# Weight units in pairs of 2 MiB, and an earlier last gate chain, in a recurrent-and-MLP trunk on 8 cores

**Trace summary.** How to read it: one execution, slowest core, us unless ns; L and a number is a source line. 1 busy time by engine, 2 the same in 40 slices (tenths; PEclk the granted TensorE clock), 3 DMA queues, 4 the chain that set the end, 5 groups by cost and what they waited for, 6 DMA issues and landing times.

```text
span 1123.9 us, 11059 instructions; the slowest of 8 cores (1111.0 to 1123.9 us)
## 1 busy us (share of the span) xinstructions
PE 1003.6 (89%) x4312; PEld 588.9 (52%) x4312; DVE 809.2 (72%) x847; ACT 597.3 (53%) x542; POOL 4.7 (0%) x16
## 2 busy tenths in 40 slices
PE   4549799999999887999999999899898999998996
PEld 1116467767777544565555555554454445544542
DVE  2455388787889875989888877897667566766862
ACT  2131345535666548868666666684345434544631
POOL 0000000000000000000000000000000000000001
PEclk9858688889999988989999999999998888789999
DMA  9999997889999979999999999999999999999995
GB/s 288 342 343 337 342 344 254 279 288 322 339 337 339 338 275 329 341 346 339 341 343 343 336 347 337 341 346 341 339 341 343 339 343 345 336 343 341 342 345 190
DMA packets 53280, 369.38 MB, mean 329 GB/s; under 512 B 5836, under 2 KB 7788, under 8 KB 9196
## 3 DMA queue, kind: packets, MB, share of 16 engines
q1 hardware_dynamic: 52940, 368.41, 96.1%
q10 hardware_dynamic: 288, 0.26, 0.1%
HBM read 368.12 MB, written 0.52 MB: 328 GB/s over the span
## 4 chain that ended last, share of the span: by engine, by line
PE 25%; DMA 19%; DVE 11%; ACT 5%; issue 2%; DVEq 0%; ACTq 0%
DMA raw<-w_ua 12%; PE ps L576 8%; DVE w_lo L1141 8%; PE ps L578 7%; PE ps L577 7%; ACT w_hi L847 4%; DMA raw<-w_dn 2%; DMA raw<-w_pa 2%; DMA raw<-w_gb 2%; DMA raw<-w_ga 2%; PE ps L725 1%; PE ps L744 0%; DVE lo_f L1329 0%; DVE tap L1294 0%; ACT L967 0%
## 5 line engine op out<-in xcount | busy, mean ns | idle before, releaser
L1141 DVE TENSOR_TENSOR w_lo<-raw,w_hi 128x2048 fp32r<-128x2048 f32 (+1 forms) x209 | 466.8, 2248 | 99.7 <-ACT w_hi L847 99.3
L847 ACT ACTIVATE w_hi<-raw 128x2048 fp32r<-128x2048 f32 (+1 forms) x209 | 391.3, 1880 | 199.7 <-DMA raw<-w_ua 72.2
L577 PE MATMUL ps<-w_hi,h_hi 128*67 128x512 f32 (+2 forms) x704 | 288.3, 410 | 0.0
L578 PE MATMUL ps<-w_lo,h_hi 128*67 128x512 f32 (+2 forms) x704 | 288.2, 409 | 0.0
L576 PE MATMUL ps<-w_hi,h_hi 128*67 128x512 f32 (+1 forms) x480 | 200.0, 417 | 32.8 <-DVE w_lo L1141 32.4
L1155 DVE SCALAR_TENSOR_TENSOR acc<-raw,cact,acc 128x1024 f32<-128x1024 f32 x92 | 118.1, 1284 | 56.3 <-DMA raw<-ada_w 54.3
L578 PEld LDWEIGHTS ps<-w_lo,h_hi 128*67 128x67 f32 (+2 forms) x704 | 101.7, 145 | 70.1 <-issue 5.4
L577 PEld LDWEIGHTS ps<-w_hi,h_hi 128*67 128x67 f32 (+2 forms) x704 | 102.4, 145 | 62.5 <-issue 4.4
L576 PEld LDWEIGHTS ps<-w_hi,h_hi 128*67 128x67 f32 (+1 forms) x480 | 69.6, 145 | 95.2 <-DVE w_lo L1141 52.1
L582 PE MATMUL ps<-h_hi,w_lo 128*128 128x512 f32 x256 | 109.1, 426 | 7.5 <-DVE h_lo L1134 4.1
L576 PE MATMUL ps<-w_hi,h_lo 128*66 128x512 f32 (+1 forms) x224 | 92.3, 412 | 17.6 <-DVE w_lo L1141 17.5
(11 more groups left out here) (167 smaller groups left out, 792.0 us busy)
## 6 DMA issues: line engine op xcount, KB each, us to landing
raw<-ada_w SPq DMA_DIRECT2D x96, 1024.0 KB, 18.4
raw<-w_ua SPq DMA_DIRECT2D x44, 1024.0 KB, 18.9
raw<-w_ul SPq DMA_DIRECT2D x44, 1024.0 KB, 19.7
raw<-w_dn SPq DMA_DIRECT2D x43, 1024.0 KB, 19.3
raw<-w_x SPq DMA_DIRECT2D x16, 1024.0 KB, 16.4
raw<-w_gr SPq DMA_DIRECT2D x16, 1024.0 KB, 12.5
raw<-w_gb SPq DMA_DIRECT2D x16, 1024.0 KB, 15.7
raw<-w_ga SPq DMA_DIRECT2D x16, 1024.0 KB, 17.1
```

What stands on the lines that cost most here:

```text
L577: pe.matmul(out, a_hi, b_hi, start=False, stop=False)
L578: return pe.matmul(out, a_hi, b_lo, start=False, stop=stop)
L847: act.activation(hi, full, ACT.Copy).then_inc(hi_made, 1)
L1141: v.tensor_tensor(lo, full, hi.bitcast(F32), ALU.subtract).then_inc(lo_made, 1)
```

**Old kernel.**

- median of 3 runs: 1123.33 us (1119.58 to 1150.86)
- the profiled execution, its own time: 1125.75 us
- its span, slowest core (core 6): 1123.9 us
- spans of the other cores: 1111.0 to 1119.4 us
- granted TensorE clock, by core: 0.878 to 0.922 of full speed
- TensorE, VectorE, ScalarE busy: 89%, 72%, 53% of the span
- bytes moved by DMA: 369.38 MB, mean 329 GB/s
- DMA packets: 53280

**Reference program.**

```python
mod = silu(c) @ ada_w + ada_b                          # six vectors: shifts, scales, gates
h = rms_norm(x, norm_mix_g) * (1 + sc1) + sh1
x_rnn, g_rnn, x_pool, g_br = split(h @ w_in + b_in)
xr = causal_dwconv(x_rnn, conv_w, conv_b)
r, i = sigmoid(heads(xr, lru_wa) + lru_ba), sigmoid(heads(xr, lru_wx) + lru_bx)
log_a = 8 * r * log_sigmoid(lam)
ya = scan(exp(log_a), sqrt(-expm1(2 * log_a)) * (i * xr)) * gelu(g_rnn)
yb = multiscale_pool(x_pool, pool_w, pool_b, pool_scale)
x = x + gt1 * ((gate_a * (ya @ proj_a) + gate_b * (yb @ proj_b)) @ w_out)
h = rms_norm(x, norm_ffn_g) * (1 + sc2) + sh2
u_act, u_lin = split(causal_dwconv(h @ w_up, ffn_conv_w, ffn_conv_b))
out = rms_norm(x + gt2 * ((silu(u_act) * u_lin) @ w_down), final_g)
```

**Modification.** From the second `gr` chunk on, two neighbouring units of a chunk lie side by side in HBM, row by row, and come in one transfer of 2 MiB with rows of 16384 bytes. The ring there is four pairs of slots, eight slots in place of nine, and a pair's load waits for both slots. The last two groups of `dn` and the `pw` unit still come one by one; `pw` has a slot of its own. The splits and products stay one unit each, and both units of a pair wait for the one transfer. ScalarE copies the sixth head's kept columns and runs the gate chain of the last head before the first split of the second `gr` chunk, not behind its second one; VectorE's matching steps come earlier too.

```diff
+PAIRS = ((5, 6), (0, 1), (2, 3), (7, 8))
+POOL_W_SLOT = 4
...
+def single(key):
+
+    name, n, k = key
+    return key[:2] == ("gr", 0) or (name == "dn" and n >= GROUPS - 2) or name in ("ada", "x", "g", "pw")
...
-        if key[0] == "g":
+            turns["hi"] = 0
+        if late and key[0] != "pw":
+            second = key[1] - (GROUPS - 2) if key[0] == "dn" and single(key) else key[2] % 2
+            if not second:
+                pair = pick(PAIRS, "late")
+            slot = pair[second]
+        elif key[0] == "pw":
+            slot = POOL_W_SLOT
+        elif key[0] == "g":
             slot = G_SLOT
-        elif late:
-            slot = pick(range(LATE_HI), "late")
...
-        raw[key] = slot, loads[slot], last.get(slot)
+        if single(key):
+            loads[slot] += 1
+            raw[key] = slot, slot, loads[slot], (last.get(slot),)
+        elif key[2] % 2 == 0:
+            loads[slot] += 1
+            raw[key] = slot, slot, loads[slot], (last.get(slot), last.get(pair[1]))
+        else:
+            raw[key] = slot, pair[0], loads[pair[0]], ()
...
-        "gr": dram("w_gr", [NQ, 4, P, UNIT]),
+        "gr": dram("w_gr", [NQ, 2, P, 2 * UNIT]),
...
             def load(key):
-                slot, _, before = raw_at[key]
-                if before:
-                    sp.wait_ge(*used(before))
-                for j, half in enumerate(halves(key)):
-                    sp.dma_start(raw[:, slot, half], w_of[key[0]][key[1], key[2], :, half]).then_inc(loaded(key, j)[0], 16)
+                slot, _, _, befores = raw_at[key]
+                name, n, k = key
+                for before in befores:
+                    if before:
+                        sp.wait_ge(*used(before))
+                if single(key):
...
+                elif k % 2 == 0:
+                    sp.dma_start(raw[:, slot:slot + 2].rearrange("p a n -> p (a n)"), w_of[name][n, k // 2]
+                                 ).then_inc(loaded(key)[0], 16)
...
@@ ScalarE
             high(keys[3])
+            keep_rec(HEADS - 2)
+            lru_decay(HEADS - 1)
             for c in range(1, len(CH)):
...
                     if c == 1 and k == 1:
-                        keep_rec(HEADS - 2)
                         keep_sums(len(BLOCKS) - 1)
                         rows_out(before)
-                        lru_decay(HEADS - 1)
-                    if c == 1 and k == 3:
+                    if c == 1 and k == 2:
                         lru_square(HEADS - 1)
...
@@ VectorE
             weight_low(keys[3])
+            lru_input(HEADS - 1)
...
                     if c == 1 and k == 2:
-                        lru_input(HEADS - 1)
                         modulation(len(BLOCKS) - 1)
-                    if c == 2 and k == 0:
+                    if c == 1 and k == 3:
                         lru_var(HEADS - 1)
```

More of the change, by code:

```diff
@@ L165, in slots @@
     raw, hi, loads, last = {}, {}, [0] * SLOTS, {}
-    turns = {"ada": 0, "x": 0, "late": 0, "hi": 0}
+    turns, pair = {"ada": 0, "x": 0, "late": 0, "hi": 0}, None
     def pick(ring, name):
@@ L174, in slots @@
         if u == late_from:
-            turns["late"], turns["hi"] = turns["ada"] % len(ADA_SLOTS), 0
-        if key[0] == "g":
+            turns["hi"] = 0
[7 more added lines that the diff above has]
+        elif key[0] == "g":
             slot = G_SLOT
-        elif late:
-            slot = pick(range(LATE_HI), "late")
         elif key[0] == "ada":
@@ L183, in slots @@
             slot = pick(X_SLOTS, "x")
-        loads[slot] += 1
-        raw[key] = slot, loads[slot], last.get(slot)
+        if single(key):
[6 more added lines that the diff above has]
+            raw[key] = slot, pair[0], loads[pair[0]], ()
         if key[0] == "g":
@@ L223, in build @@
         "g": dram("w_lru", [HEADS, 1, P, UNIT // 2]),
-        "gr": dram("w_gr", [NQ, 4, P, UNIT]),
-        "xp": dram("w_xp", [NQ // 2, 4, P, UNIT]),
+        "gr": dram("w_gr", [NQ, 2, P, 2 * UNIT]),
+        "xp": dram("w_xp", [NQ // 2, 2, P, 2 * UNIT]),
         "pw": dram("w_pool", [1, 1, P, UNIT]),
[L227 to L234, removed]
+        "ga": dram("w_ga", [NQ, 2, P, 2 * UNIT]),
+        "gb": dram("w_gb", [NQ, 2, P, 2 * UNIT]),
+        "pa": dram("w_pa", [NQ, 2, P, 2 * UNIT]),
+        "pb": dram("w_pb", [NQ, 1, P, 2 * UNIT]),
+        "wo": dram("w_wo", [NQ, 2, P, 2 * UNIT]),
+        "ua": dram("w_ua", [GROUPS, 2, P, 2 * UNIT]),
+        "ul": dram("w_ul", [GROUPS, 2, P, 2 * UNIT]),
+        "dn": dram("w_dn", [GROUPS, 2, P, 2 * UNIT]),
     }
@@ L438, in loaded @@
         def loaded(key, j=0):
-            return (last_half_in, 16) if j else (raw_in[raw_at[key][0]], 16 * raw_at[key][1])
+            return (last_half_in, 16) if j else (raw_in[raw_at[key][1]], 16 * raw_at[key][2])
         def split_of(key):
-            slot, n = raw_at[key][0], w_of[key[0]].shape[3]
+            slot, n = raw_at[key][0], min(w_of[key[0]].shape[3], UNIT)
             hi = w_hi[:, hi_at[key][0] - LATE_HI]
@@ L452, in halves @@
         def halves(key):
-            n, parts = w_of[key[0]].shape[3], 2 if key == w_keys[-1] else 1
+            n, parts = min(w_of[key[0]].shape[3], UNIT), 2 if key == w_keys[-1] else 1
             return [slice(j * n // parts, (j + 1) * n // parts) for j in range(parts)]
@@ L503, in load @@
             def load(key):
-                slot, _, before = raw_at[key]
-                if before:
-                    sp.wait_ge(*used(before))
-                for j, half in enumerate(halves(key)):
-                    sp.dma_start(raw[:, slot, half], w_of[key[0]][key[1], key[2], :, half]).then_inc(loaded(key, j)[0], 16)
+                slot, _, _, befores = raw_at[key]
[4 more added lines that the diff above has]
+                if single(key):
+                    alone = w_of[name].shape[3] <= UNIT
+                    w = w_of[name][n, k] if alone else w_of[name][n, k // 2, :, k % 2 * UNIT:(k % 2 + 1) * UNIT]
+                    for j, half in enumerate(halves(key)):
+                        sp.dma_start(raw[:, slot, half], w[:, half]).then_inc(loaded(key, j)[0], 16)
+                elif k % 2 == 0:
+                    sp.dma_start(raw[:, slot:slot + 2].rearrange("p a n -> p (a n)"), w_of[name][n, k // 2]
+                                 ).then_inc(loaded(key)[0], 16)
             sp.dma_start(par[:], params).then_inc(params_in, 16)
@@ L1551, in blocks, with in_pairs @@
     return np.ascontiguousarray(w).reshape(n // width, k // (tiles * P), P, tiles * width)
+def in_pairs(w):
+    a, k, p, n = w.shape
+    return np.ascontiguousarray(w.reshape(a, k // 2, 2, p, n).transpose(0, 1, 3, 2, 4)).reshape(a, k // 2, p, 2 * n)
 def kernel(x, c, ada_w, ada_b, norm_mix_g, w_in, b_in, conv_w, conv_b, lru_wa, lru_ba, lru_wx, lru_bx, lru_lambda,
@@ L1576 @@
         "w_lru": np.ascontiguousarray(np.concatenate(heads, 2).reshape(HEADS, 1, P, UNIT // 2)),
-        "w_gr": blocks(w_in, slice(D, 2 * D), MC, QT),
-        "w_xp": blocks(w_in, slice(2 * D, gates_at), MC, QT),
+        "w_gr": in_pairs(blocks(w_in, slice(D, 2 * D), MC, QT)),
+        "w_xp": in_pairs(blocks(w_in, slice(2 * D, gates_at), MC, QT)),
         "w_pool": np.ascontiguousarray(pool_k.reshape(1, 1, P, UNIT)),
-        "w_ga": blocks(w_in, slice(gates_at, gates_at + D), MC, QT),
-        "w_gb": blocks(w_in, slice(gates_at + D, None), MC, QT),
-        "w_pa": blocks(np.asarray(proj_a)[0], slice(None), MC, QT),
-        "w_pb": blocks(np.asarray(proj_b)[0], slice(None), MC, QT),
-        "w_wo": blocks(np.asarray(w_out)[0], slice(None), MC, QT),
-        "w_ua": blocks(up, slice(0, D_FF), MC, QT),
-        "w_ul": blocks(up, slice(D_FF, None), MC, QT),
-        "w_dn": np.ascontiguousarray(down),
+        "w_ga": in_pairs(blocks(w_in, slice(gates_at, gates_at + D), MC, QT)),
+        "w_gb": in_pairs(blocks(w_in, slice(gates_at + D, None), MC, QT)),
+        "w_pa": in_pairs(blocks(np.asarray(proj_a)[0], slice(None), MC, QT)),
+        "w_pb": in_pairs(blocks(np.asarray(proj_b)[0], slice(None), MC, QT)),
+        "w_wo": in_pairs(blocks(np.asarray(w_out)[0], slice(None), MC, QT)),
+        "w_ua": in_pairs(blocks(up, slice(0, D_FF), MC, QT)),
+        "w_ul": in_pairs(blocks(up, slice(D_FF, None), MC, QT)),
+        "w_dn": in_pairs(down),
     }
```

**Forecast.** The prediction took the weight stream to bound the kernel, TensorE close behind. From 1123.3 us it took 2 us for longer packets and 3 us for the hole: 1118 us, 8 times in 10 between 1101 and 1134 us.

**Outcome.** Run time stayed within half a per cent, down by 0.36%.

The changed kernel took 1115.88 us (median of 19 runs, 1113.0 to 1150.7); the kernel before took 1122.69 us in as many runs beside them (1116.94 to 1164.0). The ratio is 0.9964, 95% interval 0.995 to 0.9977: faster by 0.36%, about 4 us. Runs in which one half of the chip was disturbed are left out of this ratio and of all that follow; the two medians still hold them.

The account below looks back on a forecast made before the run.

Parts of the forecast that it names:

- the forecast's 5 us: Whole kernel: 2 us for fewer and longer packets plus 3 us for the hole, taken from 1123.3 us.
- The stream bounds the kernel: From 500 us on: DMA engines busy for a share of 1.00 at 340 to 343 GB/s, TensorE close behind.
- Two us for longer rows: Paired weight loads: fewer and longer packets for the same bytes gain only about 2 us.
- Three of 5.4 us from the earlier gate chain: Hole from 410 to 425 us, DMA share 0.64: worth 5.4 us, of which 3 counted as won.
- The coarser ring keeps the stream fed, with 12.7 us left from issue to landing: Eight slots, 24.5 us cycle: 12.7 us stay for a transfer needing 6.1 us, about one pair ahead.
- The forecast's strongest way to the other side: At 30 stage borders, 1 us of empty queue each: 1148 us; chance of slower by over 2% was 0.11.

Follow-up runs that it names:

- a second kernel with long rows: The changed kernel with the last head's gate chain put back behind the second gelu chunk's second split; 1.0047 of the kernel before, mean core span 1112.4 us.
- a second one with short rows: The kernel before with only the last head's gate chain moved ahead, single units in nine slots; 1.0011 of the kernel before, mean core span 1109.1 us.

**Why the prediction was right, and which of its steps failed.**

The forecast was 1118 us, within 2% of the kernel before and a little faster; the time was 1115.88 us against 1122.69 for the kernel before in the same set, a ratio of 0.9964 (0.995 to 0.9977), about 4 us. That the forecast's 5 us come so near is in part luck: 3 of them stood for a step that brought nothing.

The main cause of the gain is that a full weight stream moves more bytes in the same time with rows of 16384 bytes in 2 MiB transfers. With everything else of the change kept and each pair brought as two transfers with rows of 8192 bytes, the mean core span was 1108.8 us against 1106.2 with the long rows, and the ratio to the kernel before was 1.0011 against 0.9989. So all of the gain went with the rows and transfers (the kernel before had 1108.7 us on that chip). In the full stretch from 760 to 1060 us the rates were 342 and 344 GB/s, DMA's share 1.00 in both; on the same chip a second kernel with long rows moved 343 to 346 and a second one with short rows 341 or 342. Length of the rows and size of the transfers changed together, and no run parts them. With rows of 4096 bytes, on a second chip, the cores moved 329 to 331 GB/s where they moved 341 to 344 with the long rows, and the kernel took 1.0147 of the time before.

**The stream bounds the kernel: right.** In the stretches of the profile from 500 to 700 and from 900 to 1000 us DMA's share stayed at 0.99 to 1.00, and what moved the rate moved the time. (The forecast took 1.00 from all its stretches; the first of them had 0.99.) The forecast also said that TensorE, busy for over 93% of such a stretch, stands close behind and bounds the gain. That bound was not reached: at 344 GB/s TensorE was busy for 267 of the 300 us from 760 on, 89%, and for 94% from 500 to 700 us. Of the three stretches that the forecast read, the last, from 900 to 1000 us, was at a granted clock of 0.80, where the changed kernel had 0.93 and was busy for 87% in place of 95%.

**Two us for longer rows: right in size, by luck.** It was a guess and no row backed it. The runs gave 2.6 us on one chip. By rates the gain should be larger: 216 units of 1.05 MB come in pairs, 226 MB, and 226 MB / 342 GB/s less 226 MB / 344 GB/s is 3.8 us. About 1 us goes back at the border to the MLP, from 680 to 760 us, where the cores moved a mean of 331 GB/s with long rows and 336 with short ones, and 0.8 us from 380 to 500 us, with 327.6 and 330.0.

**Three of 5.4 us from the earlier gate chain: wrong.** This is the step that failed. The forecast took a hole in the weight stream, at 410 to 425 us on the profiled core, and counted on the last head's gate chain, run earlier on ScalarE, to win back 3 of the 5.4 us. With the chain alone moved, nine single slots and rows of 8192 bytes, the kernel took 1.0011 (0.9998 to 1.0024) of the time before, and the hole was still there: a mean of 301 GB/s over the eight cores from about 388 to 416 us, against 298 before. The profile before had said so: in that execution the chain ran from 421.6 to 429.2 us, mostly behind the hole. The trace points to the order of the slots instead. The last two loads of the second `gr` chunk go into the slots of the last two units of the first, one of them the newest in the ring; the queue waited 18.1 us for TensorE to be done with them, and the `xp` loads behind, which then went out seven in 7.5 us, waited with them. With the ring of pairs, which asks for those two slots later, the rate from 388 to 416 us was 342 to 344 GB/s, with the chain moved or not. But the hole came back behind it: from about 416 to 443 us the kernels with nine single slots moved 338 to 340 GB/s, the changed one 306, and the one with pairs and the chain in its old place 242. That the order of the slots made the first hole is read from the queue's issues and from these kernels; no run changed the order alone.

The chain's real worth is another: it makes the pairs bearable. With the pairs kept and the chain put back the kernel took 1.0047 (1.003 to 1.0064), 6.2 us more in the mean core span than with the chain ahead. ScalarE's and VectorE's splits of a pair into high and low parts then sit behind the chain, TensorE gets these parts late, and both slots of a pair come free late: the low split waited up to 9.0 us at once for ScalarE, and the stream ran at 312 GB/s from 380 to 500 us against 328. So the two parts don't add up. Alone they are worth -0.4 us (the chain, within the noise) and -3.7 us (the pairs; minus is slower), together +2.5.

**The coarser ring keeps the stream fed, with 12.7 us left from issue to landing: right in the long stretches, not at the borders.** On the profiled slowest core the median for `w_ua` was 13.3 us, down from 18.9; for the other pairs it was 12.0 to 16.3 us. The forecast's strongest way to the other side said that the margin runs out at stage borders, thirty times by 1 us. It did run out, but at two of them: in the hole from 416 us on, and at the border to the MLP. There, from 680 to 760 us, the cores moved 341 GB/s with nine single slots, 336 with the ring of pairs and short rows and 331 with long rows, about 2 us in all. Core 1 of the changed kernel, then core 1 of the kernel with the chain alone, which has nine single slots:

```profile
720.00:730.00 10.00, 9.16 (x43) 5.30 (x42) 8.30 (x11) 9.21 (x7) 0.00 (x0) 1.00 0.76 231
```

```profile
720.00:730.00 10.00, 9.56 (x45) 5.55 (x44) 9.81 (x15) 7.84 (x7) 0.00 (x0) 1.00 1.00 339
```

The Trainium skill ("DMA: Bandwidth & Descriptors", section "Why small descriptors are slow (HBM only)") gives a fixed overhead of about 3 cycles for each packet; at the 850 MHz that its "Specifications" name this is 3.5 ns, an estimate. The traces agree roughly in one step and not in the other. By the mean rates of the full stretch on one chip a packet of 16384 bytes took 16384 / (344.3 / 16) = 761 ns and two of 8192 bytes 2 x 383.2 = 766 ns, so 5 ns for one packet more. On the other chip a packet of 16384 bytes took 766 ns at 342.4 GB/s and four of 4096 bytes 4 x 198.8 = 795 ns at 329.6 GB/s, so 10 ns for each of three packets more. By the fixed cost the rows of 4096 bytes would have lost a third of what they lost. In both steps the packets under 512 B, 16 for each transfer, rise with the others, and their time is in these figures.

What stays open: why the ratios of the same change differ (0.9964, then 0.9989 with 0.9979 to 1.0, and 0.9967 with 0.9944 to 0.999). The clock is not shown to be the reason: on the chip where the ratio was 0.9967 both kernels had the same clock within 0.002, as they had where it was 0.9989. For the first set only the profiled execution of the kernel before has its clocks on record, 0.878 to 0.922 by core. The slowest core sets the time, and the mean of the cores differs less, 2.5 and 3.0 us on the two chips where it was taken for both kernels.

**What to carry to other kernels.**

Where DMA's share is 1.00, look at the GB/s beside it and try longer rows in larger transfers: here 16384 bytes gave 0.6% more rate than 8192 on one chip and 3.9% more than 4096 on another. Compare on one chip: the changed kernel's own rate was 344.3 GB/s on one and 342.4 on the other. Count what the coarser buffers take back: pairs need both slots free, and each place where the compute engines pause should be looked at before the rate is believed. And before a hole is blamed on a piece of work, check that the work lies ahead of the hole in time, look which buffer the queue asks for next and who still holds it, and read the stretch behind it too, since a hole can move.

**What the runs showed of the hardware that was not expected.**

Rows of 4096 bytes in 512 KiB transfers cost a full stream about twice what a fixed price for each packet, read from the step between 8192 and 16384 bytes, would have it: 329.6 GB/s against 342.4 on one chip, where 8192 bytes had cost 2 GB/s on the other. The 16 DMA engines were busy for a share of 1.00 at all of these rates. The same program differs by chip more than by this change: the kernel before had a mean core span of 1108.7 us on one chip and 1119.1 on another, at granted clocks of 0.938 and 0.935.
